# A hybrid attention and conv-FFN layer in split fp32: the order of the work around TensorE in the last three stages, and activation blocks split by rows

**Trace summary.** The page is one execution under the profiler, slowest core; times in us unless marked ns, Lnnn a source line. Parts: engine busy times, 40 slices in busy tenths (PEclk is TensorE's granted clock), DMA queues, the critical chain, the costliest instruction groups (busy, mean ns, idle before and its releaser), DMA issues.

```text
span 1500.1 us, 22653 instructions
## 1 busy us (share of the span) xinstructions
PE 1396.7 (93%) x9199; PEld 1352.0 (90%) x9199; DVE 838.3 (56%) x1081; ACT 577.0 (38%) x925; POOL 150.3 (10%) x296
## 2 busy tenths in 40 slices
PE   4999999999999998987999999999999989998996
PEld 4999888999999988887989899898989989998996
DVE  6123544544465432365777777777777656532643
ACT  5112234444441133354344444444444345342532
POOL 1000100000000011112121121212212110000000
PEclk8999989999999998988999999999999999999998
DMA  9111102122254422312212121221212169538562
GB/s 255 47 43 47 34 30 82 63 73 72 73 162 133 144 73 88 103 44 57 73 58 80 51 87 59 71 73 58 87 44 87 69 233 333 159 88 260 143 201 78
DMA packets 183508, 150.57 MB, mean 100 GB/s; under 512 B 16824, under 2 KB 169996, under 8 KB 183379
## 3 DMA queue, kind: packets, MB, share of 16 engines
q1 hardware_dynamic: 183418, 149.33, 31.9%
HBM read 118.43 MB, written 31.98 MB: 100 GB/s over the span
## 4 chain that ended last, share of the span: by engine, by line
PE 33%; issue 5%; POOL 5%; ACT 3%; DVE 3%; DMA 2%; SPq 1%; ACTq 0%; POOLq 0%; DVEq 0%
PE PS L1180 18%; PE PS L1324 10%; PE PS L1277 4%; POOL tpack L2426 3%; POOL ext L2429 2%; DVE ext L2174 2%; ACT conv_gate L1624 2%; DMA da_raw<-act_scratch 1%; DMA wm_raw<-in_w_down_dram 1%; ACT s_hi L1361 1%; PE PS L1308 1%; POOL tpack L2427 0%; SPq L742 0%; ACT r_copy L1361 0%; DVE wm_lo L2248 0%
## 5 line engine op out<-in xcount | busy, mean ns | idle before, releaser
L1180 PE MATMUL PS<-y_lo,s_hi 128*128 128x272 f32 x528 | 153.2, 290 | 0.0
L847 PE MATMUL PS<-h_hi,up_hi 128*128 128x364 f32 (+1 forms) x600 | 138.9, 340 | 0.0
L847 PE MATMUL PS<-h_hi,up_lo 128*128 128x364 f32 (+1 forms) x600 | 133.1, 330 | 0.0
L847 PE MATMUL PS<-h_lo,up_hi 128*128 128x364 f32 (+1 forms) x600 | 133.1, 330 | 0.0
L1324 PE MATMUL PS<-a_hi,wm_hi 128*128 128x384 f32 (+1 forms) x352 | 115.9, 329 | 7.3 <-DVE wm_lo L2248 5.8
L1324 PE MATMUL PS<-a_lo,wm_hi 128*128 128x384 f32 (+1 forms) x352 | 114.3, 325 | 0.0
L1324 PE MATMUL PS<-a_hi,wm_lo 128*128 128x384 f32 (+1 forms) x352 | 114.2, 325 | 0.0
L847 PEld LDWEIGHTS PS<-h_hi,up_hi 128*128 128x128 f32 x600 | 102.0, 190 | 10.9 <-issue 10.0
L1180 PE MATMUL PS<-yb_hi,s_hi 128*128 128x272 f32 x352 | 107.1, 304 | 4.2 <-DVE s_lo L2006 4.2
L1746 DVE TENSOR_TENSOR up_lo<-raw,up_hi 128x1024 fp32r<-128x1024 f32 x42 | 54.0, 1286 | 101.7 <-ACT up_hi L1361 101.7
L1180 PE MATMUL PS<-yb_hi,a_hi 128*128 128x272 f32 x352 | 102.4, 291 | 3.8 <-DVE a_lo L2006 3.8
(11 more groups left out here) (297 smaller groups left out, 3569.0 us busy)
## 6 DMA issues: line engine op xcount, KB each, us to landing
raw<-in_w_up_dram SPq DMA_DIRECT2D x44, 512.0 KB, 3.8
wm_raw<-in_w_down_dram SPq DMA_DIRECT2D x32, 704.0 KB, 4.7
raw<-in_w_in_dram SPq DMA_DIRECT2D x22, 512.0 KB
act_scratch<-conv_val SPq DMA_DIRECT2D x22, 512.0 KB, 2.6
dw_raw<-in_w_down_dram SPq DMA_DIRECT2D x22, 512.0 KB, 4.1
gates_scratch<-gate_st SPq DMA_DIRECT2D x16, 546.0 KB, 2.7
gates<-gates_scratch SPq DMA_DIRECT2D x16, 546.0 KB, 4.6
y_scratch<-xT SPq DMA_DIRECT2D x8, 544.0 KB, 3.9
```

The costliest lines, as they stand in the source:

```text
L847: ins = pe.matmul(PS[:, 3 * s + piece, 0:width], w[:, first_k + n, :], x[:, k, first:first + width], start=(n == 0 and q == 0), stop=(n == ...
L1180: ins = pe.matmul(PS[:, bank, 0:HALF], w[:, k, :], f(q % 2, k), start=start and k == 0 and t == 0, stop=k == KH - 1 and t == 2, skip_group ...
```

**Timings so far.**

| | before |
|---|---|
| median of 3 runs (lowest to highest) | 1502.4 us (1502.31 to 1505.8) |
| the profiled execution's own time | 1501.96 us |
| its span in the profile | 1500.1 us |
| mean granted TensorE clock | 0.958 |
| PE busy | 1396.7 us (93%) |
| DVE busy | 838.3 us (56%) |
| ACT busy | 577.0 us (38%) |
| POOL busy | 150.3 us (10%) |

**Computes.**

```python
def layer(x, ...):                      # 1024 prompt tokens and 8 x 8 sample tokens, D_MODEL 1024
    ...
    mixed = ga * (a @ w_branch_pool) + gb * (o @ w_branch_attn)
    x = x + mixed @ w_out
    f, conv_state = conv_ffn(x, conv_prefix, g_ffn, w_up, conv_w, conv_b, w_down)
    return x + f, ...

def conv_ffn(x, prefix, g_ffn, w_up, conv_w, conv_b, w_down):     # D_FF = 2816, width 3
    up = rmsnorm(x, g_ffn) @ w_up
    ext = jnp.concatenate([prefix, up], axis=1)
    c = depthwise_causal_conv(ext, conv_w) + conv_b
    gate, val = jnp.split(c, 2, axis=-1)
    return (jax.nn.silu(gate) * val) @ w_down, ext[:, -2:]
```

**Change tried.** Output projection: the store of `xT` is issued ahead of the next weight load, weight loads of the first pair are issued two chunks earlier, transposes of x stand at other places among the matmuls, and ScalarE weights `y` before it squares. In the last chunk the blocks t2, t3 and t4 are made in two parts, the first three of four rows (FIRST) and the last (LAST), in place of token halves; a new semaphore `mx_read` tells when the storage of the mixed input may be overwritten. TensorE runs p2 of the first pair ahead of p6 and p7. In the loop over pairs ScalarE's and VectorE's lists are reordered, the product of a pair is formed one iteration later and stored one later, the weight sums are made earlier, and GpSimd spreads the samples before it copies the tails. In the down projection some loads and the root of the second segment are moved.

```diff
# SP: output projection, loop, down projection
-                if m < 4:
+                sp.wait_ge(acc_free, FILL_OUT - FILL_BRANCH + m + 1)
+                sp.dma_start(y_dram[m], xT[:, 0:T]).then_inc(y_spilled, 16)
                 if m < 4:
                     c = CHUNK_OUT + m + 4
                     load_chunk(c, c % 2, out_views(m + 4, m % 2))
-                if m == 6:
+                if m == 4:
                     sp.wait_ge(w_lo, CHUNK_OUT + 7)
                     load_val(0)
-                if m == 7:
+                if m == 5:
                     sp.wait_ge(w_lo, CHUNK_OUT + 8)
                     load_gate(0)
-                sp.wait_ge(acc_free, FILL_OUT - FILL_BRANCH + m + 1)
-                sp.dma_start(y_dram[m], xT[:, 0:T]).then_inc(y_spilled, 16)
...
-                if 1 <= j < NFF - 1:
-                    store_act(j - 1)
+                if j >= 2 and j + 1 < NFF:
+                    store_act(j - 2)
...
+                if u == 8:
+                    load_act(a2_raw, 2, 0)
                 if u == 11:
...
-                    for g in range(2):
-                        load_act(a2_raw, 2, g)
-                if u == 12:
-                    for g in range(2, 4):
-                        load_act(a2_raw, 2, g)
+                if 11 <= u <= 13:
+                    load_act(a2_raw, 2, u - 10)
# PE: output projection and entry of the loop
-            project(0, 0, ready=lambda k: pe.wait_ge(mix_lo_done, k + 1))
-            for m in range(1, KD):
-                project(m, m % 2)
+            project(0, 0, 12, 18, ready=lambda k: pe.wait_ge(mix_lo_done, k + 1))
+            for m in range(1, KD - 1):
+                project(m, m % 2, 9, 18)
+            project(KD - 1, (KD - 1) % 2, 3, 14, read=mx_read)
...
-            pe.wait_ge(block_lo, BLOCK_LO["t2", 0])
+            pe.wait_ge(b21_lo, 2)
+            p2(0)
+            p2(1)
+            pe.wait_ge(t2_lo_done, 2)
             p6(0)
-            pe.wait_ge(block_lo, BLOCK_LO["t2", 1])
             p6(1)
             token_squares()
...
# ACT: last chunk of the output projection
+            act.wait_ge(t23_sub, KH - 1)
+            act.wait_ge(mx_read, 2)
+            copy(t2_hi[:, :, FIRST, :], y_part(FIRST, 0)).then_inc(t2_hi_done, 1)
+            copy_x_last(KD - 1)
+            act.wait_ge(mx_read, 4)
+            copy(t3_hi[:, :, FIRST, :], y_part(FIRST, 1)).then_inc(t3_hi_done, 1)
+            split_slot("s1", 0)
+            act.wait_ge(t4_sub, 1)
+            act.wait_ge(mx_read, 6)
+            copy(t4_hi[:, :, FIRST, :], t4_first[:, :, :, :]).then_inc(t4_hi_done, 1)
...
# ACT: loop over pairs
             for j in range(1, NFF):
                 split_slot("a12", j)
                 take_v(2 * j)
-                take_c21(2 * j - 1)
                 split_slot("s3", j)
                 split_slot("a22", j)
+                take_c21(2 * j - 1)
+                split_slot("s4", j)
+                if j + 1 < NFF:
+                    split_slot("a11", j + 1)
+                take_p1(2 * j + 1)
+                if j + 1 == NFF:
+                    row_hi(0)
+                take_r(2 * j)
                 first_tap(j - 1, 0)
-                split_slot("s4", j)
-                take_p1(2 * j + 1)
+                take_v(2 * j + 1)
+                if j + 1 < NFF:
+                    split_slot("s2", j + 1)
+                take_c21(2 * j)
                 first_tap(j - 1, 1)
                 silu(j - 1)
-                take_r(2 * j)
-                take_v(2 * j + 1)
                 if j + 1 < NFF:
-                    split_slot("a11", j + 1)
-                take_c21(2 * j)
-                if j + 1 < NFF:
-                    split_slot("s2", j + 1)
                     split_slot("s1", j + 1)
                     take_p1(2 * j + 2)
-                else:
-                    row_hi(0)
                 take_r(2 * j + 1)
# DVE: loop over pairs
             for j in range(1, NFF):
-                weight_sum_3(j)
                 add_c22(2 * j - 1)
                 add_c11(2 * j - 1)
                 split_slot_lo("a12", j)
+                if j >= 2:
+                    product(j - 2)
                 split_slot_lo("s3", j)
+                split_slot_lo("a22", j)
                 scale_rows(j - 1, 0)
-                split_slot_lo("a22", j)
                 add_c12(2 * j - 1)
                 scale_rows(j - 1, 1)
-                more_taps(j - 1, 0)
                 split_slot_lo("s4", j)
+                if j + 1 < NFF:
+                    split_slot_lo("a11", j + 1)
+                else:
+                    row_lo(0)
                 add_c22(2 * j)
-                add_c11(2 * j)
                 if j + 1 < NFF:
                     weight_sums_12(j + 1)
-                    split_slot_lo("a11", j + 1)
+                add_c11(2 * j)
+                second_tap(j - 1, 0)
+                third_tap(j - 1, 0)
+                if j + 1 < NFF:
                     split_slot_lo("s2", j + 1)
-                more_taps(j - 1, 1)
+                    weight_sum_4(j + 1)
+                second_tap(j - 1, 1)
                 add_c12(2 * j)
+                third_tap(j - 1, 1)
                 if j + 1 < NFF:
-                    weight_sum_4(j + 1)
                     split_slot_lo("s1", j + 1)
-                product(j - 1)
-                if j + 1 == NFF:
-                    row_lo(0)
+                    weight_sum_3(j + 1)
# POOL: spread_samples
+                pool.tensor_copy(spaced(row)[:, :, CSTATE:], samp).then_inc(spread, 1)
                 pool.tensor_copy(tpack[:, 0:CSTATE, ch], row[:, EXT_S - CSTATE:EXT_S])
                 pool.tensor_copy(tpack[:, CSTATE:NROW, ch].rearrange("p (b w) -> p b w", b=DEC_B),
-                                 samp[:, :, DEC_T - CSTATE:DEC_T])
-                pool.tensor_copy(spaced(row)[:, :, CSTATE:], samp).then_inc(spread, 1)
+                                 samp[:, :, DEC_T - CSTATE:DEC_T]).then_inc(tails_done, 1)
```

More of the change, by code:

```diff
@@ L118, in slot_count @@
     if j == 0:
-        return ("a11", "s2", "a12", "s1", "s3", "a22", "s4").index(x) + 1
+        return ("a11", "s1", "a12", "s2", "s3", "a22", "s4").index(x) + 1
     return 7 * j + ("a11", "s2", "s1", "a12", "s3", "a22", "s4").index(x) + 1
 def sum_count(x, j):
-    if x == "s3":
-        return 4 * j + 4 if j else 3
     if j == 0:
[L129 to L135, removed]
+        return {"s1": 1, "s2": 2, "s3": 3, "s4": 4}[x]
+    return 4 * j + {"s1": 1, "s2": 2, "s4": 3, "s3": 4}[x]
+T4_FIRST, T4_LAST = 1, 2
+T3_LOW = 2
 THIRDS = [(0, NP), (NP, NP), (2 * NP, T - 2 * NP)]
@@ L305, in hybrid_layer @@
         tpack = Place(xT_at + 8192, 3168)("tpack", [P, NROW, 2 * NFF])
+        t4_first = Place(REG_DN + 4 * ROW, 6528)("t4_first", [P, 2, KH - 1, HALF])
         at = Place(REG_H, 16 * ROW)
@@ L452, in hybrid_layer @@
         t1_sub, t1_hi, t1_low = sem("t1_sub"), sem("t1_hi"), sem("t1_low")
-        t23_sub, t4_sub, block_hi, block_lo = sem("t23_sub"), sem("t4_sub"), sem("block_hi"), sem("block_lo")
+        mx_read, t23_sub, t4_sub = sem("mx_read"), sem("t23_sub"), sem("t4_sub")
+        t2_hi_done, t3_hi_done, t4_hi_done = sem("t2_hi_done"), sem("t3_hi_done"), sem("t4_hi_done")
+        t2_lo_done, t3_lo_done, t4_lo_done, b21_lo = (sem("t2_lo_done"), sem("t3_lo_done"), sem("t4_lo_done"),
+                                                     sem("b21_lo"))
+        tails_done = sem("tails_done")
         scaled, spread, tap_done, conv_done = sem("scaled"), sem("spread"), sem("tap_done"), sem("conv_done")
+        tap2_done = sem("tap2_done")
         silu_done, prod_done, asamp_done, act_out = sem("silu_done"), sem("prod_done"), sem("asamp_done"), sem("act_out")
@@ L712, in load_row_act @@
                     sp.wait_ge(full["s1"], NHALF - 1)
-                    sp.wait_ge(act_out, 32 * (NFF - 2))
+                    sp.wait_ge(act_out, 32 * (NFF - 3))
                 elif k == 1:
@@ L717, in load_row_act @@
                     sp.wait_ge(full["a22"], NHALF)
-                elif k == NFF - 2:
+                elif k == NFF - 3:
                     sp.wait_ge(act_out, 32 * NFF)
@@ L746, in _ @@
             load_row_act(0)
-            store_act(NFF - 2)
+            store_act(NFF - 3)
             load_row(1)
@@ L753, in _ @@
             load_row_act(3)
+            store_act(NFF - 2)
             load_row(4)
@@ L757, in _ @@
             load_row_act(5)
+            load_row(6)
+            load_row_act(6)
+            sp.wait_ge(full["s4"], NHALF)
+            load_act(a1_raw, 1, 0)
             store_act(NFF - 1)
-            for k in range(6, NFF):
+            for k in range(7, NFF):
                 load_row(k)
                 load_row_act(k)
-                if k == 6:
-                    sp.wait_ge(full["s4"], NHALF)
-                if k in (6, 8, 10, 12):
+                if k in (8, 10, 12):
                     load_act(a1_raw, 1, (k - 6) // 2)
@@ L1114, in _, with project @@
```

(190 more changed lines are left out.)

37 lines of the change are left out of this document (4 added, 33 removed).

**Effect.** The edit saved 6.5% of the run time.

The kernel with the change takes 1404.5 us (median of 4, 1403.8 to 1405.7) against 1502.4 us (1500.9 to 1505.8) before: 0.9346 of the time, with a 95% interval from 0.9329 to 0.9364, or 98 us less. The profiled execution took 1404.07 us and spans 1402.3 us; TensorE is busy 1358.2 us (97% of the span), VectorE 847.8 us (60%), ScalarE 579.1 us (41%), GpSimd 117.1 us (8%), and the mean granted clock is 0.982.

What follows compares the result with a forecast made beforehand. The prediction took TensorE to set the pace, busy 451.6 of 490 us in the up-projection loop. Its terms, 50 + 8 + 7 + 5 = 70 us, gave 1432 us, range 1414 to 1456.

Steps and rivals of the forecast that it cites:

- the loop over pairs: Up-projection loop: putting take_r ahead of both taps and the silu ends TensorE's wait for r_copy; 50 us.
- the output projection: Read from 560 to 600 us: an earlier store of xT and the earlier first transpose give 7 us.
- the row part of the down projection: First part of the down projection; the forecast had no term for it, listed as 0 us.
- the entry of the loop: 640 to 690 us: blocks split by rows let work start before the last chunk's sum; 8 us.
- the columns: Down projection, 1366 to 1420 us: 7.3 us idle at clock 0.94, DMA at 0.75; spreading the loads gives 5 us.
- The main cause: Up-projection loop: ScalarE runs the second tap and silu of the previous pair before r_copy; TensorE waits 38.4 us in 21 waits.
- 56 us: Up-projection loop: the 38.4 us wait plus some 18 us of clock loss, of which the forecast took 50.
- the clock's loss: Up-projection loop: granted clock 0.96 over 451.6 us busy, some 18 us, part of which goes with the wait.
- the later product on VectorE: Up-projection loop: VectorE's product delayed by most of a period; the work fits, VectorE at about 86%.
- The slower case: VectorE, in order, waits for ScalarE and late weight loads; period 23.9 to 24.8 us, about 1515 us; chance 0.04.

**Why the prediction was right in direction and too small in size.**

The forecast was 1432 us, 1414 to 1456, faster with a chance of 0.93. The kernel is faster, by 98 us and not 70, and 1404.5 us lies below the range. What failed is the sum: three of its terms were too small, the loop over pairs (50 us, measured 62.0), the output projection (7, measured 18.9) and the row part of the down projection (nothing, measured 8.0). That is 31.9 us; the entry of the loop and the columns gave 4.4 us less than forecast.

- **The main cause was named rightly and discounted wrongly.** The forecast blamed ScalarE's order in the loop over pairs: TensorE waits for r_copy, ScalarE's copy of one product out of PSUM, which stood behind the convolution's second tap and the silu of the pair before. With that one copy moved ahead of them, and nothing else changed, the kernel took 1441.3 us, 61 us less, and the loop 444.3 us in place of 506.0, as short as with the whole change (444.0). That is the largest part of the measured 98 us, and it is shown, not argued. The forecast took 50 of its 56 us and gave no reason for the rest. With r_copy moved TensorE was busy in every microsecond of the loop, so nothing was to be taken off. The 56 us were themselves low: the idle time was right (38.4 us), but the busy time fell by 23.6 us (467.6 to 444.0) where the forecast had 18. It had multiplied the clock's loss of 0.04 by the 451.6 us that TensorE was busy in a stretch of 490 us; over the whole loop of 506 us it is 20 us, and the other 3 or so would go with the waits themselves.
- **What ScalarE waited for was read wrongly.** The forecast had the silu wait for the convolution on VectorE. In the pair that it read, the silu followed the second tap without a wait; the tap before it had waited 2.14 us for GpSimd's copy of the sample columns (44.9 us over the 21 pairs). The order on ScalarE was still what made TensorE pay: with r_copy ahead of the tap, the tap waited 1.67 us for the same copy and TensorE lost nothing.
- **The rest of the reordering was not needed for the loop.** The forecast named the later product on VectorE beside the earlier copy and did not price them apart. With the copy alone moved VectorE's list was as before, busy 379.7 of 444.3 us, and the loop was just as short.
- **The output projection was mis-sized, 7 us for 18.9.** TensorE's four waits there, for ScalarE's copy into `xT` (11.0 us), lie between 550 and 607 us; the price was read from 560 to 600 us, which holds two of them, and the stage's clock of 0.93 over 114 us busy was left out but for those 40 us. The mechanism, the store of `xT` behind a weight load on the DMA queue, was one of two that the forecast gave together. With the store alone moved ahead, the stage fell from 124.9 to 105.9 us and the kernel to 1478.9 us; with the transposes alone moved earlier it took 1502.3 us, as before. So the store was the cause, and the earlier transposes alone gave nothing; the forecast put both into one term.
- **The row part of the down projection was not in the sum, and gave 8.0 us.** The forecast gave no reason for leaving it out. Before, two waits of 3.9 us in all and a clock of 0.97 stood there. A store of activations on the DMA queue, waiting for VectorE's product, held the second row's load; that held VectorE in order, and so a sum that TensorE needed. With r_copy and the store of `xT` both moved, issuing that store behind four row loads cut this part from 99.5 to 93.6 us in the traces; the whole time, 1420.3 and 1417.1 us, is too near to show it by itself.
- **The entry of the loop came near the forecast in size, the columns did not.** The entry gave 6.8 us for 8, which does not show the forecast's ground, that blocks split by rows let work start sooner: before, 9.8 of the 11.0 us that TensorE idled there were waits for VectorE's low parts of the first pair's weights, and after, 4.8 of 7.0 us one wait for GpSimd. The columns gave 1.8 us for 5: TensorE's waits for split weights and activations fell from 7.3 to 3.6 us, but its waits for the sums into `yt` rose from 0.6 to 3.6 us. Neither stage was tested by a run of its own; which part of the change does it there stays open.
- **The slower case did not come.** It was that VectorE, in order, would set a longer period, 24.8 us for 23.9, and 1515 us; 0.9 us in 21 pairs would be 19 us, so 1521 us before any gain elsewhere. In the kernel after it is busy 382 of 444 us in the loop and holds TensorE nowhere in it.

The granted clock followed the waits: 0.96 in the loop with a wait of about 1.8 us in each pair, 1.00 once r_copy had been moved and nothing else; 0.93 in the output projection with four waits, 1.00 with the store moved and nothing else. The Trainium skill, in "TensorE: Matmul & The Clock Gate", section "A second HAM failure mode: psum-queue depth-cycling", tells of a kernel in which short idle times between groups of matmuls make the clock swing between its levels. The trace agrees: with the short waits about 20 us were lost at the lower level, beside the 38.4 us of the waits themselves.

**What to carry to other kernels.**

When one engine is busy over 90% and its idle time is one wait, look at what stands before the releasing instruction in that engine's own list; moving one instruction may give all of the gain, so price it first and alone. Count the clock with the wait: here each microsecond of idle time taken away in the loop shortened the busy time by 0.6 us more. Ask, too, what the instruction in front is waiting for: here it was a third engine's copy. Price a stage from its first to its last event and list all its waits, not from a window that happens to hold some of them, and look at a DMA queue as at an engine, since a transfer that waits holds all that is issued behind it: here a store went 5.6 us late, and that order cost 24 us of 1502.8.

**What the runs showed of the hardware that had not been expected.**

VectorE and GpSimd hold each other up here. In the kernel after the change, GpSimd's sum of squares runs in each chunk of the output projection while VectorE subtracts the weights' low part (timelines of GpSimd and VectorE, start us, us, instruction):

```profile
556.75 2.54 POOL L2475 TENSOR_TENSOR sqsum<-sqsum,sq 128x1092 f32<-128x1092 f32 x1 [10.72 <-ACT sq L1526]
```

```profile
557.65 2.71 DVE L1775 TENSOR_TENSOR up_lo<-raw,up_hi 128x1024 fp32r<-128x1024 f32 x1 [3.23 <-ACT up_hi L1364]
```

VectorE's subtraction ends 1.07 us after GpSimd's sum has ended, and takes 2.71 us where 1.23 us is the shortest in this stage. In the kernel before the two overlapped less, and its median was 1.67 us in place of 2.72. It cost nothing here, since TensorE had no wait in the stage. The Trainium skill, in "SBUF — State Buffer", section "SBUF: two separate sides", says that a VectorE operation with two inputs in SBUF and a GpSimd operation that reads SBUF share a pair of ports, which one holds for its whole instruction while the other is blocked; the end of the subtraction agrees with that.

It goes the other way too, and there it touched the main cause. In the loop of the kernel before, GpSimd's copy of the sample columns, 128x64 values, runs beside a tap of the convolution on VectorE, which has two inputs in SBUF:

```profile
1016.72 1.37 DVE L2184 SCALAR_TENSOR_TENSOR conv_gate<-ext,cols,conv_gate 128x1104 f32<-128x1104 f32 x1
```

```profile
1016.81 1.38 POOL L2429 COPY ext<-ext 128x64 f32<-128x64 f32 x1
```

The copy ends 0.10 us after the tap and takes 1.38 us, where the shortest of its kind in this loop takes 0.23 us. It is the copy that ScalarE's second tap waited for until 1018.22 us, with r_copy behind it.

GpSimd's own time in the loop fell from 97.6 to 58.1 us with the same 189 instructions, and with r_copy alone moved it stayed at 97.5 us. All of it is in two kinds of copies, of the sample columns (33.9 to 18.4 us) and of the tails (128x2, 40.6 to 16.7 us). So it comes from the rest of the reordering; that its copies run beside fewer long operations of VectorE would explain it, but no run tested that.
